# Loading the gate weights of a decoder layer as four column pieces per block in place of two partition halves

### What is the reference?

```python
xn = rms_norm(h, norm1_w)
p = xn @ w_in                       # the last 2 * 1024 columns are g_a and g_b
p_rw, q_down, kv_down, k_pe_raw, g_a, g_b = jnp.split(p, offs, axis=-1)
y_a = rwkv7_branch(p_rw, ...)       # delta-rule scan
y_b = mla_branch(q_down, kv_down, k_pe_raw, ...)   # causal attention
mixed = jax.nn.sigmoid(g_a) * y_a + jax.nn.sigmoid(g_b) * y_b
h = h + mixed @ w_out
h = h + peer_ffn(rms_norm(h, norm2_w), ...)        # 8 heads x 16 gathered experts a token
```

### What does the change do?

A block of 128 rows x 2048 columns was loaded by two DMAs, each of 64 partitions and all 2048 columns: 8 KB a partition, 512 KB a DMA. It is now loaded by four DMAs, each of all 128 partitions and 512 columns: 2 KB a partition, 256 KB a DMA. Each of the two parts that a load may be split into (`parts`) is now two DMAs of 512 columns, one half of the columns in place of one half of the partitions. The consumers wait for the count of four DMAs in place of two. The addresses in SBUF, the bytes, the order of the loads and their waits stay as they were.

```diff
             def gate_load(f, parts=(0, 1)):
 
                 for part_ in parts:
-                    sp.dma_start(w_gate[f][HALF[part_]], io["w_gate"][f][HALF[part_]]).then_inc(gate_ld[f], 16)
+                    for at_ in (part_ * D, part_ * D + T):
+                        sp.dma_start(w_gate[f][:, at_:at_ + T], io["w_gate"][f][:, at_:at_ + T]).then_inc(gate_ld[f], 16)
...
             def gate_piece(n):
                 f, side = divmod(n, 2)
-                pe.wait_ge(gate_ld[f], 32)
+                pe.wait_ge(gate_ld[f], 64)
...
-            pool.wait_ge(gate_ld[KT - 1], 32)
+            pool.wait_ge(gate_ld[KT - 1], 64)
```

### Where does the old version spend its time?

How to read it: one execution, slowest core, us unless ns; L and a number is a source line. 1 busy time by engine, 2 the same in 40 slices (tenths; PEclk the granted TensorE clock), 3 DMA queues, 4 the chain that set the end, 5 groups by cost and what they waited for, 6 DMA issues and landing times.

```text
span 464.5 us, 5671 instructions; the slowest of 8 cores (425.3 to 464.5 us)
## 1 busy us (share of the span) xinstructions
PE 277.0 (60%) x1956; PEld 128.5 (28%) x1956; DVE 221.0 (48%) x635; ACT 107.0 (23%) x337; POOL 102.3 (22%) x135
## 2 busy tenths in 40 slices
PE   0166577679989968887513764445454555544454
PEld 0046466557744415533301110000010000000000
DVE  0026468773374504239889973333333333333333
ACT  0036978454463112022122110000000000000000
POOL 0127000017000000005640023333232333333230
PEclk9988678875597988999865995555555555555556
DMA  0838587358342999944999978988988899999954
GB/s 12 257 88 253 209 292 241 95 148 234 83 103 63 216 279 414 422 198 175 358 323 341 346 264 262 267 264 247 286 254 274 244 267 272 259 266 252 256 166 165
DMA packets 20852, 109.35 MB, mean 235 GB/s; under 512 B 2752, under 2 KB 4256, under 8 KB 10688
## 3 DMA queue, kind: packets, MB, share of 16 engines
q0 software_dynamic: 9504, 67.11, 46.7%
q1 hardware_dynamic: 10880, 41.45, 28.4%
q10 hardware_dynamic: 416, 0.18, 0.2%
HBM read 108.42 MB, written 0.26 MB: 234 GB/s over the span
## 4 chain that ended last, share of the span: by engine, by line
DMA 42%; issue 5%; POOL 4%; PE 3%; DVE 2%; another core or an unknown queue 0%; POOLq 0%; ACT 0%; DVEq 0%
DMA arena<-in_peer_uv_dram,arena 42%; POOL arena L1986 4%; PE ps L1822 1%; PE ps L1773 1%; POOL arena L1992 0%; DVE arena L1886 0%; PE ps L1783 0%; DVE arena L1885 0%; DVE arena L1879 0%; DVE arena L1964 0%; PE ps L1794 0%; PE ps L2108 0%; DVE arena L1887 0%; DVE arena L1889 0%
## 5 line engine op out<-in xcount | busy, mean ns | idle before, releaser
L1822 PE MATMUL ps<-arena 128*64 128x512 f32 x256 | 110.5, 956 | 116.2 <-DVE arena L1952 116.2
L1959 DVE CUSTOM_DVE_ANT_0 arena<-arena 128x1024 f32<-128x1024 f32 x64 | 78.4, 1226 | 116.5 <-DMA arena<-in_peer_uv_dram,arena 116.3
L1986 POOL DMA_INDIRECT arena<-in_peer_uv_dram,arena x62 | 74.8, 1207 | 251.5 <-DVE arena L1908 96.9
L1822 PEld LDWEIGHTS ps<-arena 128*64 128x64 f32 x256 | 19.7, 188 | 207.5 <-issue 207.5
L1865 ACT ACTIVATE arena<-arena 128x1 f32<-128x1 f32 x64 | 13.0, 203 | 198.2 <-DVE arena L1959 198.2
L557 PE MATMUL ps<-arena 128*128 128x65 f16 (+2 forms) x408 | 26.8, 237 | 13.6 <-DVE arena L1313 12.6
L557 PEld LDWEIGHTS ps<-arena 128*128 128x128 f16 (+1 forms) x408 | 24.7, 117 | 16.2 <-issue 10.2
L1313 DVE SCALAR_TENSOR_TENSOR arena<-arena 128x1024 f16<-128x1024 f32 (+1 forms) x18 | 20.4, 1135 | 12.6 <-ACT arena L1061 12.6
L1689 POOL TENSOR_TENSOR arena<-arena,consts 128x128 f32<-128x128 f32 x20 | 8.5, 452 | 60.3 <-PE ps L606 51.7
L1952 DVE TENSOR_SCALAR arena<-consts,arena 128x64 f32<-128x64 f32 x64 | 19.9, 311 | 0.0
L905 PE MATMUL ps<-arena 128*64 128x512 f32 x64 | 17.2, 659 | 3.9 <-DMA arena<-in_w_gate_dram 3.9
(11 more groups left out here) (332 smaller groups left out, 381.5 us busy)
## 6 DMA issues: line engine op xcount, KB each, us to landing
arena<-in_w_in_dram SPq DMA_DIRECT2D x18, 512.0 KB, 4.8
arena<-in_w_gate_dram SPq DMA_DIRECT2D x16, 512.0 KB, 5.6
arena<-in_w_q_dram SPq DMA_DIRECT2D x8, 1024.0 KB, 14.8
arena<-in_w_out_dram SPq DMA_DIRECT2D x8, 512.0 KB, 15.3
arena<-in_mla_w_o_dram SPq DMA_DIRECT2D x4, 512.0 KB, 5.7
arena<-in_rw_w_o_dram SPq DMA_DIRECT2D x4, 512.0 KB, 6.0
arena<-in_peer_uv_dram,arena POOLq DMA_INDIRECT x66, 7.4
arena<-in_w_ukv_dram SPq DMA_DIRECT2D x2, 512.0 KB, 3.9
```

Source lines behind the costliest of these rows:

```text
L1822: last = pe.matmul(ps[HALF[b], 5 + b], weights[:, j % 4], rows[s][:, D + b * T:D + (b + 1) * T], start=False, stop=j == PICKS - 1)
L1959: dve.tensor_tensor_reduce(junk, rows[s][:, 0:D], xrep, 1.0, 0.0, ALU.mult, ALU.add, dots[:, j:j + 1]).then_inc(dot_done, 1)
L1986: pool.indirect_dma_start(rows[s], None, io["peer_uv"], bass.IndirectOffsetOnAxis(ap=index[:, j:j + 1], axis=0)).then_inc(row_ld[s], 16)
```

### How fast was the old version?

| | us |
|---|---|
| median of 3 runs | 463.53 (462.76 to 464.07) |
| the profiled execution | 466.37 |
| span of its slowest core (core 5) | 464.5 |
| spans of cores 0 to 7 | 458.7, 458.9, 455.8, 425.3, 460.0, 464.5, 455.9, 434.9 |

### What happened to the run time?

Change in run time: -1.0%.

The kernel with four column pieces takes 459.75 us, median of 6 runs (456.16 to 460.96), against 463.8 us, median of 6 (461.88 to 465.06), for the kernel before beside it. The ratio is 0.9898, 95% interval 0.9854 to 0.9943. The profiled execution took 460.96 us. Core 0 or core 4 was the last core in all six executions; core 4 spanned 452.8 to 457.0 us.

A forecast was written before the change was run, and what follows sets the result against it. Core 5, the slowest, was taken as bound by gate-weight traffic. Its 3.74 + 1.79 = 5.5 us was cut to a 3.5 us gain of 463.5, since core 4 would end at 460.0: predicted 460.0 us, range 457.0 to 463.6.

The forecast's parts named there:

- The rate of the new form: Late gate loads on core 5: four pieces over all 128 partitions should flow at nearly 400 GB/s, against 220 before.
- The issues: Last gate block on core 5: two more issues of about 0.57 us push its issue end from 159.54 to about 160.7.
- Its way to the other side: Gate loads: 2 KB pieces keep near 220 GB/s, last block 1.1 us later, about 465.0 us; chance of slower 0.08.
- The wait and the clock on core 5: TensorE at the last gate blocks: 3.74 us of wait and 1.79 of slow matmuls vanish, 5.5 us earlier.
- The clock term: Eight gate matmuls behind core 5's wait: without the idle stretch the granted clock stays up, saving 1.79 us.
- The step that failed: End of the kernel: core 5 falls to about 459, the end passes to core 4 at 460.0; gain 3.5 us.
- The other cores do not wait for gate weights: Gate loads outside cores 1 and 5: no wait there to remove, so no gain was counted for those cores.

### Why the prediction came true, and where one of its steps did not

**The main cause.** Gate loads that cover 128 partitions in place of 64 move more bytes in the same time, so the last gate blocks reach cores 1 and 5 before TensorE asks for them. In the kernel before core 5's DMA engines were full (share 1.02) at 220 GB/s while the late gate blocks were loading, and full at 409 GB/s behind them. The stretch of cores 1 and 5 from the first late gate issue to the query projection took 46.5 to 49.1 us (mean 47.7) in the eight traces of kernels whose late blocks go to half the partitions at a time, and 41.9 to 43.2 us (mean 42.1) in the ten traces where they go to all of them. Two experiments separate this from the finer pieces: two DMAs a block over all partitions gave the gain (ratio to the kernel before 0.9915, interval 0.9885 to 0.9945, four executions), four a block over half of them gave none (1.0004, 0.9965 to 1.0044) and showed 220 to 225 GB/s and a wait of 3.93 us for the last block again. That cores 1 and 5 get there earlier is not enough for the time to fall, as told below. The Trainium skill, SBUF — State Buffer, section "Door 1: The DMA port swizzle", states that partitions 0 to 63 reach only 8 of SBUF's 16 ports, with asymptotes near 218 and 436 GB/s; the 220 and the 409 to 422 GB/s of these traces agree, while the late gate loads over all partitions stayed between the two.

**The rate of the new form** was forecast at nearly 400 GB/s. It was lower: 277 and 308 GB/s in the two stretches between 148 and 160 us on core 5, at DMA shares of 0.89 and 0.97, and 302 and 223 on core 1, at 0.94 and 0.82. On core 5 this did not matter, as the last block was there when TensorE asked for it; on core 1 of the same trace 0.94 us of waiting was left. Pieces of 4 KB moved 329 GB/s from 148 to 154 us and saved no further time.

**The issues** were to delay the last block by 1.1 us. The group of issues grew from 11.17 to 11.82 us, 0.65 more. The prediction took 0.57 us an issue from the load behind the gates; the median issue of a gate load in the new form took 0.43 us, in the old one 0.47. Its way to the other side, that the rate stays at 220 GB/s, did not come true; its sum for it was off as well, since 463.5 + 1.1 is 464.6 us and not 465.0.

**The wait and the clock on core 5** were to give 3.74 + 1.79 = 5.5 us. Both terms came in that trace: TensorE no longer stops before the last block, and the group of eight matmuls that had run at the lower granted clock, 3.68 us in place of 1.89, no longer does. From the first late gate issue to the query projection core 5 took 41.9 us where it had taken 48.8, so 6.9; on core 1, whose waits had been 1.47 and 2.72 us without the slow group, it was 46.5 and became 43.2. A further part of what 5.5 left out is the matmuls behind the gates, which had started at the lower clock too: the next thirty took 1.09 us where they had taken 1.87. The clock term is not in every trace: on core 1 of the kernel before eight gate matmuls behind a wait of 2.72 us took 1.94 us. The difference of the means over the 18 traces, 5.6 us, is close to the 5.5.

**The step that failed** is the last one: that only cores 1 and 5 would gain and the end would pass to a core 4 that stays at 460.0 us. In the six executions of the changed kernel core 0 or core 4 did end last, but core 4 spanned 452.8 to 457.0 us. With the new form in cores 1 and 5 alone these ended 4.8 and 5.2 us earlier, core 0 ended 2.1 and core 4 3.1 us later, and the time did not fall at all: 466.62 us, ratio 1.0025 (0.9992 to 1.0058). By the prediction's account that kernel should have had the whole gain. The size was off in itself too: from a last span of 464.5 to one of 460.0 is 4.5 us, not 3.5, and no reason was given for the missing 1.0. So 460.0 us predicted and 459.75 measured agree in part by luck. Why cores 0 and 4 lose is not shown. In one trace each, core 0's DMA engines were full from 400 to 440 us and moved 371 GB/s with only cores 1 and 5 changed, in place of 402 with the whole change, and VectorE waited 53.4 us for gathered rows in place of 47.9; but core 1 beside it moved less as well, 224 in place of 234 GB/s, and core 0's expert stage was as long (189.9 us) with everything but the late blocks of cores 1 and 5 changed, where core 1 started to gather no earlier than in the kernel before (at 207.4 us against 206.6). The Trainium skill, HBM Reference, section "Specifications (TRN2)", says that the two cores of a domain share its bandwidth, about 716 GB/s; if cores 0 and 1 are such a pair, their sums here (648 GB/s before, 636 and 595 in the two traces just named) stay below that, so these traces do not show that limit.

**"The other cores do not wait for gate weights"** was true of TensorE's waits and false as a reason to leave them out. The new form in the long programs alone (cores 0, 2, 3, 4, 6 and 7) made core 0 3.3 ± 0.7 us earlier and the time 464.71 us (ratio 0.9962, 0.9919 to 1.0005). On this second chip only the whole change made the time fall clearly: 463.08 us, ratio 0.9925 (0.9885 to 0.9964), with core 0 2.4 us, core 4 1.0, core 1 6.0 and core 5 3.7 us earlier. So the measured gain needs both: the wait taken off cores 1 and 5, which ended most executions of the kernel before, and cores 0 and 4 not ending later in their place. With the new form in every program they did not; with it on cores 1 and 5 alone they did.

**What stays open.** Neither the gain of the long programs nor the loss of cores 0 and 4 is explained. Before the scan, the long programs' stretch from the load of block 1 to that of block 4 was 2.7 us shorter on average (56.6 against 59.3 us) with four pieces over all partitions, with no wait that the profile puts down to a gate load; the ranges overlap (54.2 to 59.9 and 58.1 to 61.1 us), it was as short (58.0 and 55.7 us) with four pieces over half the partitions, and it was 56.5 and 60.4 us with two over all of them. The larger difference lies in the expert stage: from the first gather to the end core 0 took 181.0 to 182.9 us in the traces of the kernel before, the whole change and the long programs alone, 184.3 and 186.4 in those of two DMAs over all and four over half the partitions, and 188.5 to 189.9 us in those of the three kernels that change only cores 1 and 5, only their late blocks, or everything but these. The last of them has the new form in the long programs, and yet its core 0 ended only 0.2 ± 0.6 us earlier and its core 4 1.2 ± 0.6 us later than in the kernel before. So the form of the long programs' loads does not decide it by itself either. The two halves do not add up well on core 4: +3.1 and -0.8 us apart, -1.0 together.

### What carries over to other kernels?

Look at GB/s beside the DMA share: engines that are full at half of what they move elsewhere in the same trace point at the shape of the transfer, and splitting a load by columns over all 128 partitions, in place of splitting it by partitions, raised the rate of the late blocks on core 5 from 220 to 308 GB/s here. A wait taken off the cores that end the time is worth little if the next cores stand a few us behind: here they even ended 2 to 3 us later when only the first were changed, so do not take their spans as fixed, and time the change on them too.

### What did the runs show of the hardware that was not expected?

- An issue of a gate load on the sync engine's queue took 465 ns at least for a DMA over 64 partitions (512 KB or 256 KB) and 327 ns at least for one over 128 (512 KB or 256 KB).
- Cores 0 and 4 ended 2.1 and 3.1 us later when nothing in their programs changed and only cores 1 and 5 loaded their gate weights in the new form. Why is not shown.
- Pieces of 2 KB a partition moved 277 and 302 GB/s at DMA shares of 0.89 and 0.94, pieces of 4 KB 329 GB/s at 0.93, in the same kind of stretch: a small difference for each busy engine, beside the factor that the partitions make.
